# Raw float32 products on four 32-column strips in place of split fp32r products, in all layers

## The chip, the cores and the metric

The program runs on all 8 cores of one Trainium2 chip, and each core works for itself: the cores exchange nothing. The metric is the device time in microseconds of the slowest core. A core has TensorE (PE, with PEld for its weight loads), VectorE (DVE), ScalarE (ACT), GpSimd (POOL) and SyncE (SP), which here issues nearly all DMAs.

## What is computed

A decoder trunk of two layers over 512 tokens of width 1024, all in float32. Every sub-layer is wrapped in RMSNorm before and after:

```python
h = swiglu(rms_norm(x, g[0]), w_gate, w_up, w_down);  x = x + 0.5 * rms_norm(h, g[1])
m = sgu_mixer(...) if i % 2 == 0 else conv_mixer(...);  x = x + rms_norm(m, g[3])
h = swiglu(rms_norm(x, g[4]), w_gate2, w_up2, w_down2);  x = x + 0.5 * rms_norm(h, g[5])

swiglu:     (silu(h @ w_gate) * (h @ w_up)) @ w_down                 # 1024 -> 2816 -> 1024
sgu_mixer:  z = gelu(h @ w_in); u, v = split(z)                      # 1024 -> 2 x 2048
            v = layer_norm(v); mixed = tril(w_spatial[g]) @ v + b    # in chunks of 128 positions
            (u * mixed) @ w_out
conv_mixer: a, gate = split(h @ w_pw1); y = a * sigmoid(gate)        # 1024 -> 2 x 1024
            y = causal depthwise conv of width 31 + b
            silu(layer_norm(y)) @ w_pw2
```

That is six sub-layers, numbered q = 0 to 5 in the kernels: ffn, sgu, ffn, ffn, conv, ffn. They hold 168 pieces of weights of 128 x 2048 float32 (1 MB each).

## The kernel before

Each core owns 64 tokens. It also computes the tokens that they depend on: 192 slots (set AB) in sub-layer 0 and in the v half of sub-layer 1, 94 slots (M: 30 before the own 64) from there to the convolution, and the own 64 (L) behind it. So no core waits for another, and each reads all the weights.

Tokens are the stationary operand of TensorE, weights stream past it in blocks of 512 columns (`WIDE`), and results stand in PSUM with tokens on the partitions. float32 weights are not multiplied as they are: each piece is split into `w_hi` (ScalarE, function `hi`, L665; in the last sub-layer 384 columns by VectorE, L865) and `w_lo = w_raw - w_hi` (VectorE, `lo`, L869, some pieces or columns by GpSimd, L592), both of type fp32r. Activations are split likewise (`xs` at L687 and L889, `h_split` at L734 and L923). `products` (L1223 to L1229) then forms the sum of three fp32r products, x_hi w_hi + x_hi w_lo + x_lo w_hi, for a set of up to 128 tokens (PLAIN). For a set of 64 tokens (PACKED) the hi and lo rows stand side by side as 128 stationary columns, and two products do; the two halves of the result are then on different partitions and are added, by ScalarE (`lo_rows`, L702) and VectorE (`summed`, L903).

Within a sub-layer `in_step` runs over steps of 512 columns (256 of gate, 256 of up), each with 8 k-tiles in two pieces. ScalarE applies the function (L726), VectorE the product with the gate (L911, `h_plain`, `h_packed`), TensorE turns the result (L1312), and `out_step` multiplies by the second matrix. `output`, `turn_back` (L1376) and `residual` (L1011, the new `x_fm`) end the sub-layer; `squares` on GpSimd prepares the next one's norm. The convolution makes products with shifted inputs on VectorE (L1041), ScalarE (L744) and GpSimd (L642); TensorE adds most of them with an identity (L1388). Sums over channels are products with ones (L1394). The mix (L1327, L1328), the taps and these sums are products of plain float32 operands.

Pieces arrive in 8 raw slots, and in buffers that are free for a time; hi parts have 4 slots. The order on every engine is written out by hand (`split_in_step`, `due`).

Of the kernel before, what the change touches and what calls it, by code (L numbers as in the profile page):

```python
# [7 lines left out]
F32 = mybir.dt.float32  # L25
F32R = mybir.dt.float32r
# [3 lines left out]
P = 128  # L30
# [17 lines left out]
BEFORE = TAPS - 1  # L48
MID = BEFORE + OWN
A_SLOTS, B_SLOTS = P, OWN  # L50
SLOTS = A_SLOTS + B_SLOTS
# [3 lines left out]
PLAIN, PACKED = 0, 1  # L55
AB, M, L = "AB", "M", "L"
SETS = {AB: (PLAIN, PACKED), M: (PLAIN,), L: (PACKED,)}
ROWS = {(AB, PLAIN): A_SLOTS, (AB, PACKED): B_SLOTS, (M, PLAIN): MID, (L, PACKED): OWN}
TOKENS = {AB: slice(0, SLOTS), M: slice(0, MID), L: slice(BEFORE, MID)}

WIDTH = {AB: 2 * SLOTS, M: 2 * MID, L: 2 * OWN}
HI = {AB: slice(0, SLOTS), M: slice(0, MID), L: slice(0, OWN)}

# [4 lines left out]
RAW_SLOTS, HI_SLOTS = 8, 4  # L68
HALF = WIDE // 2

FFN_STEPS, SGU_STEPS, CONV_STEPS = 2 * D_FF // WIDE, 2 * SGU_DIM // WIDE, 2 * D_MODEL // WIDE
V_STEPS = SGU_STEPS // 2
SUBS = [("ffn", FFN_STEPS, FT // 2, AB, 0, 1), ("sgu", SGU_STEPS, ST // 2, M, 2, 3), ("ffn", FFN_STEPS, FT // 2, M, 4, 5),
        ("ffn", FFN_STEPS, FT // 2, M, 6, 7), ("conv", CONV_STEPS, KT // 2, L, 8, 9), ("ffn", FFN_STEPS, FT // 2, L, 10, 11)]
LAST = len(SUBS) - 1
SLAB_PIECES = 4
FIRST_PIECE = [sum(2 * n + m for _, n, m, *_ in SUBS[:q]) for q in range(len(SUBS) + 1)]
N_PIECES = FIRST_PIECE[-1]

def in_mode(q, s):

    return {0: AB, 1: AB if s < V_STEPS else M, 5: L}.get(q, M)

def out_mode(q):
    return SUBS[q][3]

def in_piece(q, s, half):
    return FIRST_PIECE[q] + 2 * s + half

def out_piece(q, j):
    return FIRST_PIECE[q] + 2 * SUBS[q][1] + j

END = N_PIECES - 1
SPARE_RAW = {
    "h_split": [(FIRST_PIECE[4] - 1, in_piece(LAST, 0, 1))],
    "operand": [(in_piece(1, SGU_STEPS - 1, 1), END)],
    "spatial": [(out_piece(1, 1), END)],
    "gain": [(FIRST_PIECE[2] - 1, in_piece(4, 0, 1)), (FIRST_PIECE[5] - 1, END)],
    "shift": [(FIRST_PIECE[2] - 1, in_piece(4, 0, 1)), (FIRST_PIECE[5] - 1, END)],
}
SPARE_HI = {"v_plain": [(FIRST_PIECE[4] - 1, END)], "v_packed": [(out_piece(1, 3), END)], "u": [(out_piece(1, 3), END)]}

def place_pieces(slots, spare):

    spans = {**{slot: [(None, END)] for slot in range(slots)}, **spare}
    last_in = dict.fromkeys(spans)
    placed = []
    for g in range(N_PIECES):
        free = []
        for n, place in enumerate(spans):
            for after, until in spans[place]:  # L120
                if g <= until and (after is None or after < g):
                    passed = max((p for p in (after, last_in[place]) if p is not None), default=-1)
                    free.append((passed, n, place))
        passed, _, place = min(free)
        last_in[place] = g
        placed.append((place, None if passed < 0 else passed))
    return placed

RAW_PLACED = place_pieces(RAW_SLOTS, SPARE_RAW)  # L130
HI_PLACED = place_pieces(HI_SLOTS, SPARE_HI)

AHEAD, AHEAD_LATE = 4, 7
LATE = in_piece(4, CONV_STEPS - 1, 1)

def due(g):

    last = g + (AHEAD if g < LATE else AHEAD_LATE)  # L140
    return [n for n in range(last if g != LATE else g + AHEAD, last + 1) if n < N_PIECES]

def split_in_step(q, s):

    first = in_piece(q, s, 0) - (q == LAST)
    return first, first + 1

TURN_LAG = 2  # L150
TURN_AFTER = (1, 3)

def split_in_out_step(q, j):
    return out_piece(q, j) - (q == LAST)

CONV_ON_POOL = (2, 5, 8, 9, 10, 11)
POOL_COLUMNS, VECTOR_HI_COLUMNS = 896, 384

def vector_hi_columns(g):

    return VECTOR_HI_COLUMNS if g >= FIRST_PIECE[LAST] + AHEAD_LATE else 0

def pool_columns(g):

    if g >= FIRST_PIECE[LAST]:
        return POOL_COLUMNS
    if g >= FIRST_PIECE[4]:
        return PIECE if g - FIRST_PIECE[4] in CONV_ON_POOL else 0
    return PIECE if g - 2 in FIRST_PIECE[1:] else 0

BACK_TILES = 2

def turns():

    uses = []
    for q, (kind, n_in, *_rest) in enumerate(SUBS):
        uses.append(("stat", q))
        uses += [("turn", q, s) for s in range(V_STEPS if kind == "sgu" else n_in)]
        uses += [("back", q, k) for k in range(0, KT, BACK_TILES)]
    return uses
# [3 lines left out]

ALTERNATING = [t for t in TURNS if t[0] != "back" or t[2] < 2 * BACK_TILES]

SUMMED_TAPS = (range(0, 13), range(0, 9))
SCALED_TAPS = (range(0), range(9, 19))
OWN_TAPS = (range(13, 21), range(19, 23))  # L200
POOL_TAPS = (range(21, TAPS), range(23, TAPS))
TAP_SLOTS = 4
HALF_TILES = KT // 2
EARLY_SUMMED = (2, 6)
EARLY_TAPS = (6, 12)
LATE_TAPS = (2, 7)
TAPS_BEFORE_SUMS = 2

def tap_order(h):  # L210

    own = [(w, j) for j in OWN_TAPS[h] for w in ("mul", "add")]
    products = [("product", j) for j in SUMMED_TAPS[h]]
    n = -(-len(products) // len(own))
    return [op for i, o in enumerate(own) for op in [o] + products[n * i:n * i + n]] + products[n * len(own):]

def sum_order():

    of_act = [(1, j) for j in SCALED_TAPS[1]]  # L220
    of_dve = [(h, j) for h in range(2) for j in SUMMED_TAPS[h]]
    order = of_dve[:EARLY_SUMMED[1]]
    for i, tap in enumerate(of_dve[EARLY_SUMMED[1]:]):
        order += [tap] + of_act[i:i + 1]
    return order

TAP_ORDER = [tap_order(h) for h in range(2)]
SUM_ORDER = sum_order()
FIRST_SUM = [next(tap for tap in SUM_ORDER if tap[0] == h) for h in range(2)]  # L230
LAST_SUM = [[tap for tap in SUM_ORDER if tap[0] == h][-1] for h in range(2)]

LATE_SUMMED = SUM_ORDER.index((1, [j for op, j in TAP_ORDER[1][:LATE_TAPS[1]] if op == "product"][-1])) + 1
# [29 lines left out]
def build_trunk(nc, x_in, params, spatial, causal, sgu_gain_shift, sgu_bias, weights, out):  # L263
    with ExitStack() as ctx:
# [7 lines left out]
        def sb(name, shape, dt=F32, at=None):  # L272
            n = 4 * int(np.prod(shape[1:]))
            return nc.alloc_sbuf_tensor_at(name, shape, dt, offset=region(n) if at is None else at)

        x_fm = sb("x_fm", [P, KT, SLOTS])
        operand_at = region(4 * (KT * WIDTH[AB] + KT * SLOTS))
        xs_flat = sb("xs", [P, KT * WIDTH[AB]], F32R, at=operand_at)
        sq_all = sb("sq", [P, KT, SLOTS], at=operand_at + 4 * KT * WIDTH[AB])  # L280
        sq_mid = sb("sq_mid", [P, KT, MID], at=operand_at + 4 * KT * WIDTH[M])

        mid_at = region(4 * (ST * WIDTH[M] + 3 * SGU_DIM))
        h_flat = sb("h_split", [P, FT * WIDTH[AB]], F32R, at=mid_at)
        g_split = sb("g_split", [P, ST, WIDTH[M]], F32R, at=mid_at)
        v_at = mid_at + 4 * ST * WIDTH[M]
        v = [sb("v_plain", [P, SGU_DIM], at=v_at), sb("v_packed", [B_SLOTS, SGU_DIM], at=v_at + 4 * SGU_DIM)]
        u = sb("u", [MID, SGU_DIM], at=v_at + 8 * SGU_DIM)
        assert FT * WIDTH[AB] <= ST * WIDTH[M] + 3 * SGU_DIM  # L290

        gain_at = region(2 * 4 * SGU_DIM)
        sgu_g = sb("sgu_g", [P, SGU_DIM], at=gain_at)
        sgu_shift = sb("sgu_shift", [P, SGU_DIM], at=gain_at + 4 * SGU_DIM)
        conv_in = sb("conv_in", [P, KT, MID], at=gain_at)
        conv_at = gain_at + 4 * KT * MID
        conv_y = sb("conv_y", [P, KT, OWN], at=conv_at)
        conv_pool = sb("conv_pool", [P, KT, OWN], at=conv_at + 2048)
        conv_sq = sb("conv_sq", [P, KT, OWN], at=conv_at + 4096)  # L300
        tap_own = sb("tap_own", [P, 2, HALF_TILES, OWN], at=mid_at + 4 * PIECE)
        tap_dve = sb("tap_dve", [P, TAP_SLOTS, HALF_TILES, OWN], at=conv_at + 6144)
        tap_pool = sb("tap_pool", [P, 2, HALF_TILES, OWN], at=conv_at + 10240)
        ln_sum = sb("ln_sum", [P, 2, OWN], at=conv_at + 12288)
        ln_root = sb("ln_root", [P, OWN], at=conv_at + 12800)
        ln_inv = sb("ln_inv", [P, OWN], at=conv_at + 13056)
        assert 4 * KT * MID + 13312 <= 2 * 4 * SGU_DIM

        plain_at = region(4 * 4 * HALF)  # L310
        act_plain = sb("act_plain", [P, 2, HALF], at=plain_at)
# [1220 lines left out]
```

## Time and profile before

| | us |
|---|---|
| median of 3 runs (731.19 to 733.71) | 732.05 |
| the profiled execution | 732.36 |
| its span on the slowest core (cores 721.7 to 730.6) | 730.6 |
| TensorE busy | 619.1 |
| VectorE busy | 583.2 |
| ScalarE busy | 433.3 |
| GpSimd busy | 234.3 |
| read from HBM | 180.10 MB, mean 247 GB/s |

Busy time of TensorE is the union of its records, and a record lasts beyond the start of the next, so the distance between starts tells more of its rate than the busy share does. [...]

### The profile page before, as it was taken

Reading aid. Unit: us, or ns where it says so; the run is one execution under the profiler, and the core shown is the slowest. Engines: PE = TensorE matmul, PEld = TensorE weight load, DVE = VectorE, ACT = ScalarE, POOL = GpSimd, SP = SyncE. Lnnn points to the kernel's source line nnn. Section 1 sums busy time; section 2 is a strip of 40 time slices with the busy share of each in tenths; the row PEclk is TensorE's granted clock in tenths of the full one; section 3 lists DMA queues with packets and bytes.
Section 4 is the critical chain, followed back from the end, with each engine's and each line's share of the span. In section 5 each row is a group of like instructions: output and inputs, shape, how many; then the busy total and the mean of one; then the engine's idle time right before and its main releaser. Section 6 shows DMA issues by size and latency. Waiting matters only on the chain. (4 is left out here: it accounts for less than half of the span.)

```text
span 730.6 us, 7006 instructions; the slowest of 8 cores (721.7 to 730.6 us)
## 1 busy us (share of the span) xinstructions
PE 619.1 (85%) x2564; PEld 450.2 (62%) x2564; DVE 583.2 (80%) x601; ACT 433.3 (59%) x477; POOL 234.3 (32%) x136
## 2 busy tenths in 40 slices
PE   3979999999999899899998999997862757765865
PEld 2767777888687566566665666664531645543653
DVE  5667666644868988699897899887899578999995
ACT  4476565544467746677784877865660378564451
POOL 3200000000540652300004100006899149777670
PEclk9989999999899999899999999998985579888786
DMA  8999655656277979999999999999930069789400
GB/s 204 316 325 334 246 193 210 229 193 228 98 230 234 311 218 316 335 338 338 340 320 339 339 340 342 327 336 328 342 138 0 1 211 309 253 267 283 172 0 14
DMA packets 28144, 180.80 MB, mean 247 GB/s; under 512 B 4176, under 2 KB 4432, under 8 KB 6864
## 3 DMA queue, kind: packets, MB, share of 16 engines
q1 hardware_dynamic: 27968, 180.19, 75.2%
q8 instruction: 20, 0.33, 0.2%
q10 hardware_dynamic: 144, 0.19, 0.1%
q14 instruction: 12, 0.10, 0.0%
HBM read 180.10 MB, written 0.26 MB: 247 GB/s over the span
## 5 line engine op out<-in xcount | busy, mean ns | idle before, releaser
L869 DVE TENSOR_TENSOR w_lo<-w_raw,w_hi 128x2048 fp32r<-128x2048 f32 (+1 forms) x94 | 213.0, 2274 | 57.6 <-ACT w_hi L665 57.1
L665 ACT ACTIVATE w_hi<-w_raw 128x2048 fp32r<-128x2048 f32 (+1 forms) x100 | 186.3, 1873 | 61.6 <-PE bank L1224 33.1
L592 POOL TENSOR_TENSOR w_lo<-w_raw,w_hi 128x896 fp32r<-128x896 f32 (+1 forms) x20 | 65.3, 3273 | 273.5 <-ACT w_hi L665 273.5
L1227 PE MATMUL bank<-w_hi,xs 128*94 128x512 f32 (+1 forms) x284 | 116.9, 412 | 14.3 <-DVE w_lo L880 13.5
L1228 PE MATMUL bank<-w_lo,xs 128*94 128x512 f32 (+1 forms) x296 | 119.1, 402 | 0.0
L1229 PE MATMUL bank<-w_hi,xs 128*94 128x512 f32 (+1 forms) x284 | 113.7, 400 | 0.0
L1223 PE MATMUL bank<-w_hi,xs 128*128 128x512 f32 x172 | 74.3, 432 | 6.2 <-DVE summed L903 4.8
L1224 PE MATMUL bank<-w_lo,xs 128*128 128x512 f32 x184 | 75.4, 410 | 0.0
L1227 PEld LDWEIGHTS bank<-w_hi,xs 128*94 128x94 f32 (+1 forms) x284 | 50.3, 177 | 32.1 <-issue 13.5
L1228 PEld LDWEIGHTS bank<-w_lo,xs 128*94 128x94 f32 (+1 forms) x296 | 52.6, 178 | 16.1 <-issue 0.6
L1229 PEld LDWEIGHTS bank<-w_hi,xs 128*94 128x94 f32 (+1 forms) x284 | 50.1, 177 | 17.3 <-issue 0.8
L726 ACT ACTIVATE act_plain<-bank,pre_inv 94x256 f32<-94x256 f32 (+1 forms) x37 | 17.4, 469 | 52.7 <-PE bank L1229 52.7
L1223 PEld LDWEIGHTS bank<-w_hi,xs 128*128 128x128 f32 x172 | 35.4, 206 | 16.8 <-DVE summed L903 6.7
L1224 PEld LDWEIGHTS bank<-w_lo,xs 128*128 128x128 f32 x184 | 37.0, 201 | 7.7
L1227 PE MATMUL bank<-w_hi,h_split 128*94 128x512 f32 (+1 forms) x104 | 41.0, 395 | 0.0
L1229 PE MATMUL bank<-w_hi,h_split 128*94 128x512 f32 (+1 forms) x104 | 40.7, 391 | 0.0
L1388 PE MATMUL bank<-tap_dve,ident 128*128 128x256 f32 x44 | 19.2, 547 | 23.5 <-DVE tap_dve L1041 23.5
L1228 PE MATMUL bank<-w_lo,h_split 128*94 128x512 f32 (+1 forms) x100 | 39.1, 391 | 0.0
L869 DVE TENSOR_TENSOR w_lo<-w_raw,w_hi_u 128x2048 fp32r<-128x2048 f32 (+1 forms) x15 | 33.5, 2232 | 1.5 <-ACT w_hi_u L665 1.3
L592 POOL TENSOR_TENSOR w_lo_shift<-w_raw_shift,w_hi 128x2048 fp32r<-128x2048 f32 (+1 forms) x2 | 7.3, 3630 | 83.8 <-ACT w_hi L665 83.8
L726 ACT ACTIVATE act_packed<-summed,pre_inv 64x256 f32<-64x256 f32 x22 | 11.0, 502 | 38.7 <-DVE summed L903 38.3
L1224 PE MATMUL bank<-w_lo,h_split 128*128 128x512 f32 x72 | 30.2, 420 | 0.0
(262 smaller groups left out, 1320.7 us busy)
## 6 DMA issues: line engine op xcount, KB each, us to landing
w_raw<-weights SPq DMA_DIRECT2D x129, 1024.0 KB, 12.4
w_raw_operand<-weights SPq DMA_DIRECT2D x10, 1024.0 KB, 15.5
w_raw_spatial<-weights SPq DMA_DIRECT2D x10, 1024.0 KB, 14.6
w_raw_gain<-weights SPq DMA_DIRECT2D x7, 1024.0 KB, 16.4
w_raw_shift<-weights SPq DMA_DIRECT2D x7, 1024.0 KB, 16.8
w_raw<-weights SPq DMA_DIRECT2D x16, 256.0 KB, 9.9
sgu_g<-sgu_gain_shift SPq DMA_DIRECT2D x1, 1024.0 KB, 23.3
sgu_shift<-sgu_gain_shift SPq DMA_DIRECT2D x1, 1024.0 KB, 26.7
```

The lines of the kernel that those rows point to most:

```text
L592: pool.tensor_tensor(rest(g)[:, at], raw(g)[:, at], rounded(g)[:, at].bitcast(F32), ALU.subtract).then_inc(pool_lo_done.now(g), 1)
L665: act.activation(rounded(g)[:, at], raw(g)[:, at], ACT.Copy).then_inc(hi_done.now(g), 1)
L726: act.activation(dst, src, func, scale=scale).then_inc(func_done.now((q, s, c)), 1)
L869: dve.tensor_tensor(rest(g)[:, at], raw(g)[:, at], rounded(g)[:, at].bitcast(F32), ALU.subtract).then_inc(lo_done.now(g), 1)
L1223: pe.matmul(dst, both, w_h, start=start, stop=False)
L1224: return pe.matmul(dst, both, w_l, start=False, stop=stop)
L1227: pe.matmul(dst, x_h, w_h, start=start, stop=False)
L1228: pe.matmul(dst, x_h, w_l, start=False, stop=False)
L1229: return pe.matmul(dst, x_l, w_h, start=False, stop=stop)
L1388: pe.matmul(bank[CONV_BANKS[h]][:, 0:HALF_TILES * OWN], ident[:], slots[:, n].rearrange("p k n -> p (k n)"), start=((h, j) == FIRST_SUM[h] ...
```

## The change

Nothing is split. The raw float32 weights and activations go to TensorE, and `w_hi`, `w_lo`, `lo_rows`, `summed` and all fp32r tiles are gone. Tokens are cut in bands of 32: six bands for 192 slots, three for 96 (30 tokens before the own ones become 32), two for the own 64. One band's 32 tokens fill 32 columns of the array. `in_tile` issues four products on the four strips: the same tokens, four different steps (a super of `SUPERS`), each writing to its own 32 partitions of one PSUM bank. In `out_tiles` the four strips hold four blocks of 256 output columns.

```diff
-BEFORE = TAPS - 1
-RAW_SLOTS, HI_SLOTS = 8, 4
+BEFORE = 32
+SLOTS = 192
+BAND = 32
+STRIPS = P // BAND
+ALL, M, L = (0, 1, 2, 3, 4, 5), (0, 1, 2), (1, 2)
+FFN_SUPERS = ((0, 1, 2, 3), (4, 5, 6, 7), (8, 9, 10))
+SUBS = [("ffn", [(n, ALL) for n in FFN_SUPERS], ALL, (3, 4, 4), 0, 1),
+        ("sgu", [((0, 1, 2, 3), ALL), ((4, 5, 6, 7), M)], M, (4, 4), 2, 3),
...
+        ("conv", [((0, 1, 2, 3), M)], L, (4,), 8, 9),
+        ("ffn", [(n, L) for n in FFN_SUPERS], L, (4, 3, 2, 1, 1), 10, 11)]
+RING = 14
+DVE_TAPS, ACT_TAPS, OWN_TAPS = range(0, 14), range(14, 22), range(22, TAPS)
...
-                pe.matmul(dst, x_h, w_h, start=start, stop=False)
-                pe.matmul(dst, x_h, w_l, start=False, stop=False)
-                return pe.matmul(dst, x_l, w_h, start=False, stop=stop)
...
+            def in_tile(q, n, half, j, band):
...
+                for g, s in enumerate(steps):
+                    piece = ("in", q, s, half)
...
+                    ins = pe.matmul(sums(phase, band)[strip(g), :], xs[:, k, tokens(band)], raw(piece)[:, j * WIDE:(j + 1) * WIDE],
+                                    start=(k == 0), stop=(k == KT - 1))
...
+            def out_tiles(q, j, band):
...
+                for kk in range(2):
+                    kt = 2 * j + kk
+                    for g in range(STRIPS):
+                        at = kk * D_MODEL + g * Y_WIDE
+                        ins = pe.matmul(sums(phase, band)[strip(g), 0:Y_WIDE], out_operand(q, kt, band), raw(piece)[:, at:at + Y_WIDE],
+                                        start=(kt == 0), stop=(kt == 2 * N_OUT[q] - 1))
...
+            def in_chunk(q, n, half, middle, after):
+                bands = SUBS[q][SUPERS][n][1]
+                for pos, band in enumerate(bands):
+                    for j in range(SLABS):
+                        in_tile(q, n, half, j, band)
...
+            def mean_square(q, band):
+                pe.wait_ge(*y_step.at((q, band, "ms")))
...
+                for g in range(STRIPS):
+                    ins = pe.matmul(square_root_column(("out", q), band)[strip(g)], same_token[:], y_ms[:, col(pos)], start=True, stop=True)
```

Pieces come into a ring of 14 slots in the order in which they are used. A chunk is four steps' pieces of one half of k; all bands pass over it before its slots come free. A channel's moments now lie on four strips, so `mean_square` adds them over the strips with a 0/1 matrix (`same_token`), for y and, as `v_moment`, for v. The gate, the product and the new x are made band by band. The mix runs by bands as well, with masked 32 x 32 blocks of w_spatial (`w_mix`), whose tables come by 68 small DMAs behind piece 18. In the convolution every operation works on all 8 channel tiles at once (512 columns), GpSimd has no part, and the order is: 14 taps as products of VectorE and 8 of ScalarE, added by TensorE, and 9 that VectorE multiplies and adds itself; then the sums over channels, one after the other.

## Rows read from the trace of the kernel before

**Rows 1.** The page's busy times, shares of the span and instructions.
```profile
PE 619.1 (85%) x2564; PEld 450.2 (62%) x2564; DVE 583.2 (80%) x601; ACT 433.3 (59%) x477; POOL 234.3 (32%) x136
```
**Rows 2.** Busy time by stage: window, length, engines, PEclk, DMA share, GB/s.
```profile
12.00:189.00 177.00, 171.40 (x745) 136.44 (x745) 115.38 (x128) 97.21 (x105) 15.56 (x7) 0.98 0.75 254
189.00:296.00 107.00, 100.21 (x423) 70.78 (x423) 89.02 (x87) 66.56 (x61) 43.29 (x22) 0.95 0.77 236
296.00:396.00 100.00, 97.08 (x431) 66.91 (x430) 86.36 (x78) 74.17 (x68) 10.58 (x6) 0.97 1.00 333
396.00:499.00 103.00, 96.42 (x430) 66.57 (x429) 90.01 (x78) 74.52 (x68) 10.08 (x6) 0.97 1.00 336
499.00:601.00 102.00, 67.40 (x244) 47.14 (x243) 81.96 (x107) 50.99 (x93) 71.01 (x48) 0.75 0.47 160
601.00:731.00 130.00, 86.41 (x304) 62.15 (x302) 117.52 (x122) 66.49 (x77) 81.30 (x34) 0.82 0.58 186
```
**Rows 3.** The chain of waits in the last stage: start, us, what.
```profile
634.46 1.49 ACT w_hi L665
...
636.82 0.68 DVE summed L903
637.69 1.42 DVE w_hi L865
639.27 2.92 issue
642.19 2.28 DVE h_packed L911
```
**Rows 4.** Groups of instructions on the page: the split of a piece.
```profile
L869 DVE TENSOR_TENSOR w_lo<-w_raw,w_hi 128x2048 fp32r<-128x2048 f32 (+1 forms) x94 | 213.0, 2274 | 57.6 <-ACT w_hi L665 57.1
L665 ACT ACTIVATE w_hi<-w_raw 128x2048 fp32r<-128x2048 f32 (+1 forms) x100 | 186.3, 1873 | 61.6 <-PE bank L1224 33.1
```
**Rows 5.** Timeline of TensorE at 332 us, fp32r: start, us, what.
```profile
332.68 0.39 PE L1227 MATMUL bank<-w_hi,xs 128*94 128x512 f32 x1
332.91 0.39 PE L1228 MATMUL bank<-w_lo_shift,xs 128*94 128x512 f32 x1
```
**Rows 6.** Timeline of TensorE in the float32 mix, 243 to 245 us.
```profile
243.13 0.39 PEld L1327 LDWEIGHTS bank<-v_plain,w_s 128*94 128x94 f32 x2
...
243.36 0.38 PE L1327 MATMUL bank<-v_plain,w_s 128*94 128x256 f32 x1
...
243.57 0.38 PE L1327 MATMUL bank<-v_plain,w_s 128*94 128x256 f32 x1
...
243.88 0.24 PEld L1328 LDWEIGHTS bank<-v_packed,w_s 64*94 64x94 f32 x2 [0.36 <-issue]
...
244.48 0.24 PEld L1327 LDWEIGHTS bank<-v_plain,w_s 128*94 128x94 f32 x2 [0.36 <-issue]
```
**Rows 7.** Timeline: three transposes, and two weight loads of 94 columns.
```profile
256.12 0.43 PE L1301 MATMUL bank<-ident,gated 94*128 94x94 f32 x3 [2.40 <-DVE gated L961]
...
187.18 0.24 PEld L1403 LDWEIGHTS bank<-ones,w_s 128*94 128x94 f32 x2
```
**Rows 8.** Groups of weight loads by form: busy us, mean ns.
```profile
L1228 PEld LDWEIGHTS bank<-w_lo,h_split 128*128 128x128 f32 x44 | 8.3, 188 | 1.6
...
L1291 PEld LDWEIGHTS bank<-ones,sq 128*64 128x64 f32 x4 | 0.4, 134 | 0.0
```
**Rows 9.** Timeline: the first product.
```profile
11.82 0.76 PE L1227 MATMUL bank<-w_hi,xs 128*128 128x512 f32 x1 [11.82 <-DVE w_lo L880]
```
**Rows 10.** Convolution taps by line: duration in ns, min/median/max, first and last start.
```profile
L1041 DVE TENSOR_TENSOR tap_own<-conv_in,par x12: 410/834/946, 521.6 to 571.3; 128x256 f32<-128x256 f32 x12
...
L744 ACT ACTIVATE tap_act<-conv_in,par x40: 332/333/350, 532.4 to 543.5; 128x64 f32<-128x64 f32 x40
```
**Rows 11.** The chain of waits: the second channel sum.
```profile
577.71 3.69 PE bank L1394 x16
```
**Rows 12.** Busy time of TensorE between 60 and 180 us, PEclk, DMA share, GB/s.
```profile
60.00:180.00 120.00, 120.00 (x527) 1.00 0.67 231
```

More of the change, by code:

```diff
@@ L78 @@
[L78 to L127, printed above, removed]
@@ L130 @@
[L130 to L155, printed above, removed]
@@ new lines, with stay_before, pairs @@
+STAYS = [(phase, band) for phase in BASE for band in bands_of(phase)]
+def stay_before(phase, band):
+    n = STAYS.index((phase, band))
+    same = [stay for stay in STAYS[:n] if bank_of(*stay) == bank_of(phase, band)]
+    return same[-1] if same else None
+def pairs(bands):
+    return [bands[n:n + 2] for n in range(0, len(bands), 2)]
+def turns():
+    found = []
+    for q, sub in enumerate(SUBS):
+        found.append(("stat", q))
+        if sub[KIND] == "ffn":
+            found += [("turn", q, n, pair) for n, (_, bands) in enumerate(sub[SUPERS]) for pair in pairs(bands)]
+        elif sub[KIND] == "sgu":
+            found += [("moment", 0), ("moment", 1)] + [("turn", q, 1, (band,)) for band in M]
+        else:
+            found += [("turn", q, 0, pair) for pair in pairs(M)] + [("taps",), ("channels", 0), ("channels", 1)]
+    return found
@@ L280, in build_trunk @@
[L280 to L288, printed above, removed]
@@ new lines, in build_trunk @@
+        y_scaled = Signal(sem("y_scaled"), out_bands)
+        act_tap = Signal(sem("act_tap"), ACT_TAPS)
+        conv_act = Signal(sem("conv_act"), ["squares"] + [("z", k) for k in range(KT)])
+        token_ready = Signal(sem("token_ready"), ["same"])
+        made = Signal(sem("made"), [e for e in in_bands if not is_kind(e[0][1], "sgu")])
+        pre_scaled = Signal(sem("pre_scaled"), range(len(SUBS)))
+        y_step = Signal(sem("y_step"), [(q, band, w) for q, band in out_bands for w in ("stats", "mv", "ms")])
@@ L559, in _ @@
+            for band in L:
+                sp.wait_ge(*x_step.at((LAST, band, "x")))
+                sp.dma_start(out[:, :, tokens(band - 1)], x_fm[:, :, tokens(band)]).then_inc(out_stored, 16)
+            sp.wait_ge(out_stored, 16 * len(L))
+        SGU_DMAS = STRIPS * (2 * len(ALL) + len(M) + 2)
         @block.gpsimd
@@ new lines, in squares @@
+            def squares(q, band):
+                at = tokens(band)
+                pool.wait_ge(*x_step.at((q - 1, band, "x")))
+                pool.wait_ge(*turn_done.at(("stat", q - 1)))
+                pool.tensor_tensor(sq[:, :, at], x_fm[:, :, at], x_fm[:, :, at], ALU.mult).then_inc(squared.now((q, band, "eight")), 1)
+                for n, before, word in ((4, "eight", "four"), (2, "four", "two"), (1, "two", "one")):
+                    pool.wait_ge(*squared.at((q, band, before)))
+                    pool.tensor_tensor(sq[:, 0:n, at], sq[:, 0:n, at], sq[:, n:2 * n, at], ALU.add).then_inc(squared.now((q, band, word)), 1)
@@ L653, in _ @@
+            pool.wait_ge(*masked.at(masked.events[-1]))
+            for q in range(1, len(SUBS)):
+                for band in SUBS[q - 1][OUT_BANDS]:
+                    squares(q, band)
         @block.scalar
@@ L1292, in sums_of_squares, with stat, turn @@
+            def stat(q):
+                use = ("stat", q)
+                wait_turn_bank(use)
+                bands = SUBS[q][SUPERS][0][1]
+                for pos, band in enumerate(bands):
+                    pe.wait_ge(*squared.at((q, band, "one") if q else (0, "one")))
+                    for g in range(STRIPS):
+                        ins = pe.matmul(turn_bank(use)[strip(g), col(pos)], sq[:, 0, tokens(band)], ones[:, 0:1], start=True, stop=True)
                 ins.then_inc(turn_done.now(use), 1)
-            def turn(q, s):
-                use = ("turn", q, s)
-                free_turn_bank(use)
+            def turn(use):
+                _, q, n, pair = use
+                wait_turn_bank(use)
@@ new lines, in channel_sums @@
+            def channel_sums(n):
+                use = ("channels", n)
+                wait_turn_bank(use)
+                pe.wait_ge(*(conv_act.at("squares") if n else conv_dve.at("sum")))
+                of = conv_sq if n else conv_y
+                for k in range(KT):
+                    ins = pe.matmul(turn_bank(use)[:, 0:OWN], ones[:], of[:, k, :], start=(k == 0), stop=(k == KT - 1))
+                ins.then_inc(turn_done.now(use), 1)
+            def in_chunk(q, n, half, middle, after):
+                bands = SUBS[q][SUPERS][n][1]
+                for pos, band in enumerate(bands):
+                    for j in range(SLABS):
+                        in_tile(q, n, half, j, band)
+                        if j == 1 and pos == 0:
+                            middle()
+                    after(pos)
```

1582 lines of the change are left out of this document (597 added, 985 removed), and 5 rows, old and new, of the table BASE.

## The prediction

> **What bounds the kernel now.** I read four views. The page's busy shares come first: TensorE is the busiest engine, VectorE is close behind it [rows 1]. Such shares are a mean over stages, so the busy times by stage come next, cut where each sub-layer's first write of x_fm starts: 0, 189, 296, 396, 499, 601 and 731 us [rows 2]. The reader is to see three regimes. In the first two stages TensorE streams almost without a gap and the transfers are at three quarters. In the third and fourth the DMA share is 1.00 at 333 to 336 GB/s: 33 MB of weights a stage set the time, TensorE just keeps up. In the last two neither is full: TensorE is busy for 67 of 102 and 86 of 130 us. The chain of waits says why: in the last stage it goes in a circle through VectorE's pieces of w_hi, its h_packed, "issue", ScalarE's w_hi and VectorE's summed [rows 3]. There the split of the weights is the bound. Over the span the splitting costs ScalarE 1.9 us and VectorE 2.3 us for a piece of 1 MB [rows 4]. The fifth stage holds the convolution, in which TensorE waits for single products of VectorE.
>
> **What TensorE does in both kernels.** Before, a block of 512 columns costs three fp32r products for up to 128 tokens, or two for 64 packed ones. [...] After, the operands are float32. How the chip does that is seen in the spatial mixing, which is float32 already: each product is two records with a weight load each, and the second stream starts 0.21 us after the first, which for 256 columns is two cycles a column; the second record's weight load runs under the first stream [rows 6]. So a 512-column float32 product is 2 x 0.427 = 0.853 us, four times an fp32r one. The change pays this with a quarter of the array for 32 tokens, and puts four such products on four strips of 32 columns. If the four run side by side, a group (four strips, one band, one k-tile) costs 2 x (0.427 + 0.014) = 0.88 us. In products of 512 columns, 96 tokens (three bands) then cost 3/4 x 4 = 3 fp32r products, as before; 192 tokens cost 6 instead of 5; 64 cost 2, as before. No column strip appears in the trace of before, so the whole forecast hangs on how far they overlap.
>
> **Groups.** Into the sub-layers: supers x 8 k-tiles x bands = 144, 72, 72, 72, 24, 48: 432. Out of them (256 columns a strip): k-tiles x bands = 132, 48, 66, 66, 16, 44: 372. The out group streams 2 x 0.227 = 0.45 us but holds eight loads and eight products. The shortest distance between records in the trace is 0.08 us (loads of 94 columns) to 0.09 (transposes) [rows 7], which would make it 0.64; the loads here have 32 columns, so 0.45 and 0.64 are the bounds, and I take 0.53, their middle. For the in group the same 8 x 0.08 fits under the stream. If a strip's next load can't start until the strip's other operand has been taken, a load is exposed once a group: loads take 0.188 and 0.134 us for 128 and 64 columns [rows 8], 0.84 ns a column, so 0.107 for 32: bound 0.96.
>
> **Small TensorE work.** A switch of the array's tiling shows as "issue" 0.36 us before the next load of the mix, and its two products take 0.60 us a pair in place of 0.43: 0.17 us a switch [rows 6]. A turn of h is up to four transposes at 0.093 and two switches: 0.7 us; a turn back of y 0.5; a mean-square or a band of the sums of squares is eight tiny strip records, 0.64 at most, 0.4 taken. Mixing is 22 groups of 256 columns, 0.53 each.
>
> **The sum by stage,** in us, groups + small work, against before [rows 2]:
> - First: start 12 (the first product is at 11.8 now [rows 9], behind 0.6 MB and a split; then it is behind 1.8 MB and no split) + 144 x 0.88 + 132 x 0.53 + 9 turns 6.3 + 6 bands back 5.6 + sums 2.4 = 223, against 189. Six bands pay for 192 tokens what five products did, and the third super uses three strips of four.
> - Second: 63.4 + 25.4 + mix 11.7 + 8.2 = 109, against 107. The normalisation of v (12 VectorE operations of 512 columns, some 0.7 each, 8.4) lies under the 16 groups (14 us) of u that follow the moments; without that cover it would cost those 8.
> - Third and fourth: 63.4 + 35.0 + 8.2 = 107 each, against 100 and 103. 33 pieces at 336 GB/s are 103 us: the transfers stay just below.
> - Fifth: 21.1 + 8.5 + 4.5 + convolution 35 = 69, against 102. The products are made on 512 columns: 32 VectorE operations; alone, 256 columns take 0.41 [rows 10], so with the same 0.15 fixed some 0.69, 22 us. The 0.83 median of now has GpSimd at work beside it; the change takes GpSimd out of the convolution. ScalarE's eight taps are 64 x 0.333 = 21 us beside it. Then two channel sums of 3.7 each, the time of one now [rows 11], and three VectorE passes, root and the first SiLUs: 13 together.
> - Last: 42.2 + 23.3 + 4.8 + tail 4 = 74, against 130. Ahead of it lie up to 14 pieces in the ring, loaded during the convolution; the other 19 need 59 us, so TensorE sets this stage. This is where the split's removal pays: w_hi, w_lo and summed are gone from the circle of [rows 3]; what is late next is TensorE itself.
>
> Total 688. Gate, product, new x and squares lie on ScalarE, VectorE and GpSimd under groups (a band's gate and product are 0.47 + 0.48 us against 7 us of groups). At the six ends the last band's moments, root, scale, turn and new x (three 256-column operations, 0.42 each) stand behind each other; TensorE has 3.5 us a band of the next sub-layer as cover, so I count 1.5 each, 9. SyncE gets 68 small table loads behind piece 18; the ring's 13 other pieces cover its issue time in the slow first stage, so nothing. The dense stages now run at a mean granted clock of 0.95 to 0.98 [rows 2]: 2% of some 600, 12. Span 709; the profiled run was 732.36 at a span of 730.6, 1.8 outside, and the median of the runs is 732.05. Forecast 711.
>
> [...] Between 60 and 180 us all eight cores stream without a gap and the granted clock is 1.00 [rows 12]. [...]
>
> **The rivals.**
> - In-order streams. The two records of a product go to the same strip, so the second waits for the first. If nothing passes it, the next strip's first record starts only with the second record of this one: two strips at a time. In [rows 6] records start strictly in order and a strip's second only as the first ends. [...] Price: in group 4 x 0.44 = 1.76, +380; out group 0.91, +141: 1232 us, slower than before. It decides from an in group of 0.93 on, when 21 us of slack are gone. [...]
> - Loads not hidden. Each strip pays its load between its streams: 2 x (0.427 + 0.107) = 1.07 and 2 x (0.213 + 0.107) = 0.64: +82 and +41, 834 us. [...] Against: in [rows 5, 6] every load runs under a stream.
> - Nothing overlaps, so that the strips do nothing: 8 x 0.44 and 8 x 0.227 a group, about 2330 us. Nothing in the trace excludes it.
>
> **How the numbers follow.** Full overlap 0.62, loads not hidden 0.18, in-order streams 0.17, none 0.03. In full overlap the bounds are -33 (out group 0.45) with the waits of 9 gone, 668, and +41 +35 (0.64 and 0.96), 787: that case's own range. About 0.3% is what a measurement here tells from no change. Of its 0.62, 0.44 are faster, 0.04 the same, 0.14 slower; the other cases are slower: 0.44, 0.04, 0.52. The range reaches to the second case with some spread, 668 to 870; the two that are left out hold 0.20.
>
> **What would show it.** Right: in the third stage four MATMUL records within a few tens of ns, then 0.43 us to the next four; the DMA share near 1.00 in the third and fourth stages; first stage 35 us longer, last 55 us shorter, fifth 33 shorter. Wrong: starts 0.2 us apart on average (in order), or pairs of loads with streams apart by 0.11 (loads); an out group above 0.64; the convolution above 40 us; a last stage that ends on DMA.

## The result, and the profile after

The changed kernel takes 663.62 us (median of 9 runs, 662.4 to 730.95) against 732.12 us beside it: a ratio of 0.907, 95% interval 0.905 to 0.908. The forecast was 711, the range 668 to 870: faster, as forecast, but by 69 us in place of 21, and just below the range. The profiled execution took 662.64 us with a span of 660.5. The ratios are of undisturbed executions alone: in some, such as the one of 730.95 us, the cores of one half of the chip are granted a lower clock (0.85 to 0.91, against 0.96 to 0.98 on the others) and take longer.

The page's busy times, against [rows 1], its granted clock (in tenths of full speed), and its transfers:

```profile
PE 612.4 (93%) x6952; PEld 257.0 (39%) x6952; DVE 103.4 (16%) x254; ACT 102.6 (16%) x227; POOL 50.5 (8%) x107
PEclk9989999999999999999999999999999979799998
GB/s 203 280 299 339 185 44 217 328 355 192 193 135 151 229 176 170 310 351 281 343 330 336 333 338 339 330 332 333 339 329 342 324 338 276 51 296 319 329 346 144
```

TensorE's records went from 2564 to 6952 while its busy time is nearly the same (619.1 and 612.4 us). VectorE fell from 583 to 103 us, ScalarE from 433 to 103. The kernel has one engine left that counts, and the transfers.

Busy time by stage, which answers to [rows 2] (window, length, PE, PEld, DVE, ACT, POOL, PEclk, DMA share, GB/s; the cuts are the first product of the next sub-layer):

```profile
151.00:214.00 63.00, 62.98 (x1132) 36.09 (x1130) 9.99 (x32) 6.17 (x13) 6.46 (x14) 1.00 0.53 172
214.00:310.00 96.00, 96.00 (x1230) 42.25 (x1226) 23.91 (x57) 15.86 (x24) 5.01 (x12) 1.00 0.78 251
310.00:406.00 96.00, 96.00 (x1140) 41.42 (x1132) 11.04 (x31) 12.08 (x24) 5.66 (x13) 1.00 1.00 335
406.00:502.00 96.00, 95.45 (x1124) 41.99 (x1119) 10.62 (x30) 12.08 (x24) 4.91 (x12) 1.00 0.99 334
502.00:579.00 77.00, 64.41 (x476) 27.64 (x465) 31.10 (x62) 29.43 (x90) 5.88 (x13) 0.89 0.78 261
579.00:660.50 81.50, 67.12 (x762) 27.51 (x762) 8.00 (x23) 9.56 (x18) 3.36 (x8) 0.97 0.84 286
```

| stage | before | forecast | after |
|---|---|---|---|
| first | 189 | 223 | 214 |
| second | 107 | 109 | 96 |
| third | 100 | 107 | 96 |
| fourth | 103 | 107 | 96 |
| fifth | 102 | 69 | 77 |
| last | 130 | 74 | 81.5 |
| not in a stage | | 21 | |

The stages before are cut at the first write of the new x. That comes 4 us ahead of the next sub-layer's first product in the first stage (189 and 193) and 1 in the second (296 and 297), so at one cut, the first product, the first stage grew by 21 us, not 25. At that cut the fifth stage fell from 102 to 76 us and the last from 128 to 81.

The chain of waits is now mostly TensorE (80% of the span). Pieces of it from the first stage and around the second stage's end (start, us, what):

```profile
78.00 34.46 PE bank L772 x312
112.46 0.59 PE bank L807 x4
...
306.48 1.75 PE bank L823 x32
308.24 0.37 PE bank L855 x2
...
312.62 0.17 PE bank L846 x8
...
321.89 0.18 PE bank L787 x23
```

32 records of `out_tiles` (L823), four groups, take 1.75 us: 0.437 a group. A turn of four transposes (L807) costs 0.59, a turn back (L855) 0.37, a mean-square (L846) 0.17, the sums of squares of three bands (L787) 0.18. The last stage ends otherwise:

```profile
613.78 3.65 PE bank L772 x24
...
619.00 31.63 DMA w_raw<-weights
650.76 1.10 PE bank L823 x16
```

There the chain goes over a transfer: the last pieces arrive late. All waits of TensorE for transfers (us in total, times, longest):

```profile
PE bank L772 <- DMA w_raw<-weights: 23.3, 6, 15.1
PE bank L823 <- DMA w_raw<-weights: 6.6, 8, 1.7
```

By stage these are 20.5 us in the first (15.1 before the first product, then 5.2 that end at 46 us), 2.5 in the fifth and 6.4 in the last.

### The profile page after: what moved, and what is told of

It is laid out like the page before. It is cut to its first block, busy times and chain, and to the rows that moved or that the text cites. A ratio compares the mean times of both kernels' runs of the same rounds, so it can differ in the third digit from the quotient of the medians.

```text
span 660.5 us, 15041 instructions; the slowest of 8 cores (645.4 to 660.5 us)
## 1 busy us (share of the span) xinstructions
PE 612.4 (93%) x6952; PEld 257.0 (39%) x6952; DVE 103.4 (16%) x254; ACT 102.6 (16%) x227; POOL 50.5 (8%) x107
## 4 chain that ended last, share of the span: by engine, by line
PE 80%; DMA 12%; SPq 5%; DVE 2%; ACT 1%; issue 1%; DVEq 0%
PE bank L772 51%; PE bank L823 21%; DMA w_raw<-weights 12%; SPq L403 4%; PE bank L889 3%; PE bank L807 2%; PE bank L879 1%; PE bank L855 1%; PE bank L899 1%; PE bank L798 0%; DVE add_x L624 0%; DVE x_fm L627 0%; SPq L407 0%; PE bank L846 0%; ACT y L527 0%
## 5 line engine op out<-in xcount | busy, mean ns | idle before, releaser
L772 PE MATMUL bank<-w_raw,xs 128*32 128x512 f32 x3232 | 385.9, 597 | 26.3 <-DMA w_raw<-weights 23.3
L772 PEld LDWEIGHTS bank<-w_raw,xs 128*32 128x32 f32 x3232 | 119.8, 111 | 261.0 <-issue 252.6
L823 PE MATMUL bank<-w_raw,h_fm 128*32 128x256 f32 x2464 | 141.8, 380 | 6.6 <-DMA w_raw<-weights 6.6
L823 PEld LDWEIGHTS bank<-w_raw,h_fm 128*32 128x32 f32 x2464 | 80.6, 110 | 59.9 <-issue 13.8
L593 DVE SCALAR_TENSOR_TENSOR h<-bank,pre_inv,gate 128x256 f32<-128x256 f32 (+1 forms) x45 | 21.7, 483 | 252.5 <-ACT gate L501 249.5
L501 ACT ACTIVATE gate<-bank,pre_inv 128x256 f32<-128x256 f32 (+1 forms) x45 | 21.3, 473 | 180.6 <-PE bank L772 180.6
L823 PE MATMUL bank<-w_raw,g_fm 128*32 128x256 f32 x384 | 21.4, 380 | 0.0
L455 POOL TENSOR_TENSOR sq<-sq 128x128 f32<-128x128 f32 (+2 forms) x51 | 18.0, 353 | 4.0
L889 PE MATMUL bank<-tap_dve,ident 128*128 128x512 f32 x28 | 15.5, 681 | 2.0 <-DVE tap_dve L714 2.0
L807 PEld LDWEIGHTS bank<-ident,h 128*128 128x128 f32 (+1 forms) x90 | 9.0, 140 | 18.4 <-issue 18.4
L537 ACT ACTIVATE tap_act<-conv_in,par 128x64 f32<-128x64 f32 x64 | 15.7, 333 | 1.5 <-PE bank L889 1.4
L807 PE MATMUL bank<-ident,h 128*128 128x128 f32 (+1 forms) x90 | 14.8, 280 | 0.7 <-DVE h L593 0.7
L823 PEld LDWEIGHTS bank<-w_raw,g_fm 128*32 128x32 f32 x384 | 12.1, 110 | 8.1 <-issue 0.5
L855 PE MATMUL bank<-ident,y 128*128 128x128 f32 x38 | 8.4, 304 | 3.6 <-ACT y L527 3.6
L823 PE MATMUL bank<-w_raw,z_fm 128*32 128x256 f32 x128 | 9.2, 457 | 2.5 <-ACT z_fm L572 2.5
```

What stands on the lines that cost most here:

```text
L455: pool.tensor_tensor(sq[:, 0:n, at], sq[:, 0:n, at], sq[:, n:2 * n, at], ALU.add).then_inc(squared.now((q, band, word)), 1)
L501: act.activation(gate[rows, i % 2, :], src[rows, 0:HALF], func, scale=scale).then_inc(func_done.now((phase, band)), 1)
L537: ins = act.activation(tap_act[:, n % TAP_SLOTS, k, :], conv_in[:, k, CONV_AT + j:CONV_AT + j + OWN], ACT.Copy, scale=dw[:, k, j:j + 1])
L593: dve.scalar_tensor_tensor(out=h[rows, i % 6, :], in0=sums(phase, band)[rows, HALF:], scalar=pre_inv[rows, col(pos)], in1=gate[rows, i % 2 ...
L772: ins = pe.matmul(sums(phase, band)[strip(g), :], xs[:, k, tokens(band)], raw(piece)[:, j * WIDE:(j + 1) * WIDE], start=(k == 0), stop=(k ...
L807: ins = pe.transpose(to[:, t, m, 0:many], h[0:rows, in_bands.index((phase, band)) % 6, m * P:(m + 1) * P], ident[0:rows, 0:rows])
```

## The experiments

**How strips overlap (e1).** A kernel of thirteen stretches of float32 products, each on its own lines:

```diff
+            # four strips 512
+            for k in range(16):
+                pe.matmul(*ops(0, 512, k), start=True, stop=True)
+                pe.matmul(*ops(1, 512, k), start=True, stop=True)
+                pe.matmul(*ops(2, 512, k), start=True, stop=True)
+                pe.matmul(*ops(3, 512, k), start=True, stop=True)
```

> Nothing of the trunk is computed: each core loads x and one piece and TensorE runs twelve stretches of float32 products, each stretch on lines of its own: the full array, one, two, three and four strips of 512 columns, four strips of 256, 128, 64 and 32 columns, four strips with two and with four products in a row on each, four strips with a 128 x 128 transpose behind each group, the full array again. Rival 'in order' (two strips at a time): two strips 1.28 to 1.71, four strips 1.71 or more. If weight loads are exposed: 1.07 for four. The floor of a record (load and stream): 256 columns 0.44 a group if there is none; at 128 columns 0.22 without a floor, 0.43 with one of 0.054; at 32 columns the floor alone: between 0.2 and 0.64 a group. With a transpose behind each group: 0.3 to 0.5 us more than without.

The timeline of TensorE in the stretch with four strips (one line for each strip, L241 to L244; start, us, what):

```profile
79.69 0.59 PE L241 MATMUL bank<-w,x_fm 128*32 128x512 f32 x1
79.72 0.59 PE L242 MATMUL bank<-w,x_fm 128*32 128x512 f32 x1
79.73 0.59 PE L243 MATMUL bank<-w,x_fm 128*32 128x512 f32 x1
79.73 0.59 PE L244 MATMUL bank<-w,x_fm 128*32 128x512 f32 x1
80.12 0.59 PE L241 MATMUL bank<-w,x_fm 128*32 128x512 f32 x1
...
80.15 0.59 PE L242 MATMUL bank<-w,x_fm 128*32 128x512 f32 x1
...
80.16 0.59 PE L243 MATMUL bank<-w,x_fm 128*32 128x512 f32 x1
...
80.16 0.59 PE L244 MATMUL bank<-w,x_fm 128*32 128x512 f32 x1
```

All four strips start within 0.04 us, and again 0.43 us later with the second record of the product. In the program both records of strip 0 stand ahead of the first of strip 1, so a strip takes records in while another one's stream runs. The first starts of the stretches, by line (duration min/median/max in ns, first and last start):

```profile
L229 PE MATMUL bank<-w,x_fm x32: 592/592/617, 32.0 to 45.4; 128*32 128x512 f32 x32
L232 PE MATMUL bank<-w,x_fm x32: 592/593/593, 45.8 to 59.1; 128*32 128x512 f32 x32
L241 PE MATMUL bank<-w,x_fm x32: 592/592/592, 73.3 to 86.6; 128*32 128x512 f32 x32
L247 PE MATMUL bank<-w,x_fm x48: 379/379/379, 87.0 to 97.1; 128*32 128x256 f32 x48
L253 PE MATMUL bank<-w,x_fm x64: 272/273/273, 97.3 to 104.2; 128*32 128x128 f32 x64
L259 PE MATMUL bank<-w,x_fm x64: 219/219/243, 104.3 to 110.1; 128*32 128x64 f32 x64
L281 PE MATMUL bank<-w,x_fm x8: 592/592/617, 132.1 to 153.5; 128*32 128x512 f32 x8
```

Sixteen turns of one, two, three or four strips last 13.4 to 13.8 us: 0.86 each, whatever the number of strips. Four strips of 256 columns take (97.3 - 87.0) / 24 = 0.43, of 128 columns 7.0 / 32 = 0.22.

At 64 columns the mean is 5.9 / 32 = 0.184, but it hides pauses. The timeline of one strip (L259) just behind the longest of them:

```profile
109.00 0.24 PE L261 MATMUL bank<-w,x_fm 128*32 128x64 f32 x1 [1.74 <-issue]
...
109.37 0.22 PE L259 MATMUL bank<-w,x_fm 128*32 128x64 f32 x1
...
109.43 0.22 PE L259 MATMUL bank<-w,x_fm 128*32 128x64 f32 x1
```

The strip starts a record every 0.055 us, so a turn of eight records takes 0.11, 0.014 a record, where my bound was 0.08. At 512 columns a strip starts a record every 0.43 us, 0.84 ns a column; at that pace the two streams of 64 columns are 0.11, so by this estimate a turn takes here too what its streams take. The rest of the 0.184 is time without a record, 1.74 us of it at once, that the profile puts down to "issue"; what the sequencer did in it is not shown. The stretch of 32 columns has such pauses too (1.93 and 2.43 us), and its mean, 7.3 / 32 = 0.23 a turn, says nothing of the array.

The first starts of a turn on strip 0 with two products in a row on each strip:

```profile
120.10 0.59 PE L271 MATMUL bank<-w,x_fm 128*32 128x512 f32 x1
...
121.81 0.59 PE L271 MATMUL bank<-w,x_fm 128*32 128x512 f32 x1
...
123.53 0.59 PE L271 MATMUL bank<-w,x_fm 128*32 128x512 f32 x1
```

**Where the gain comes from (e2, and e6 beside the changed kernel).** The kernel before without its split: all products take the rounded halves of the first four pieces, every piece is still transferred and waited for.

```diff
-            return w_hi[HI_PLACED[g][0]]
+            return w_hi[g % SLAB_PIECES]
...
-            return [done.at(g) for done in (lo_done, pool_lo_done) if g in done.count]
+            return [loaded(g)]
...
             def hi(g):
+                return
...
             def lo(g):
+                return
...
-                w_h, w_l = rounded(g)[:, at], rest(g)[:, at]
+                w_h = w_l = rounded(g)[:, at]
```

> The kernel before with its weight split left out: the products take the rounded halves of the first four pieces for all pieces, every piece is still transferred and waited for, and no hi or lo part of a later piece is made. TensorE has the same products. Theory 'the gain is the removed split': the first four stages change little (176 to 189, 100 to 107, 98, 98 to 100 us), the fifth falls to about 90 and the last from 130 to about 85, in all 640 to 660 us, about what the changed kernel takes (663.6), so strips themselves bring nothing but the right to leave the split out. Rival 'the strips bring speed of their own': this kernel stays above 700 us.

> The kernel before with its weight split left out (the products take the rounded halves of the first four pieces), beside the changed kernel on one chip. Theory 'the gain is the removed split': 648 to 655 us, 8 to 16 us less than the changed kernel, because its first stage has five products where the strips do six, and its convolution is the longer one. Rival 'the strips bring speed of their own': longer than the changed kernel.

The changed kernel beside it:

> The changed kernel as it is, as the base for the three other kernels of this comparison on one chip. Both theories: 0.907 of the kernel before (0.905 to 0.908 so far), 662 to 666 us where the granted clock of the first stages is 1.00. Where it is granted 0.81 in the first stages, as in e4_ring_16, these last 214 / 0.81 = 264 us at most and the whole some 700 us.

651.19 us in e2, 650.63 in e6, against 661.62 for the changed kernel and 730.26 for the one before on the chip of e6. The removal of the weight split alone is worth 80 us, more than the whole change. All else that changes along (strips and bands, a ring of 14 slots, another order and convolution) brings none of it, and together costs 11; no run takes these parts one by one. In the profile of e2 the writes of the new x begin at 180, 282, 382, 482 and 562 us and the span is 650:

```profile
L1015 DVE SCALAR_TENSOR_TENSOR x_fm<-bank,half_gain,x_fm x8: 405/414/418, 179.7 to 185.0; 128x192 f32<-128x192 f32 x8
...
L1015 DVE SCALAR_TENSOR_TENSOR x_fm<-bank,half_gain,x_fm x8: 304/309/318, 481.7 to 485.4; 128x94 f32<-128x94 f32 x8
...
L1015 DVE SCALAR_TENSOR_TENSOR x_fm<-bank,par,x_fm x8: 272/278/285, 562.3 to 565.6; 128x64 f32<-128x64 f32 x8
```

Stage by stage that is 180, 102, 101, 100, 81 and 88. The next sub-layer's first product comes at 184 here and at 214 with the strips: the first stage is the changed kernel's whole disadvantage, 30 us. Some 10 of them are not the arrays' work but weights that come later: TensorE waits 20.5 us for transfers in the changed kernel's first stage and 10.7 for its first operands in e2's. From there to the end it takes 660.5 - 214 = 446.5 against 650 - 184 = 466, so it gains 20 of it back. This kernel is no rival in practice: it computes with wrong weights, and without lo parts the products lose what the split is for; it still splits the activations and adds the two halves of packed products. It only tells what the split costs.

**What transfers cost (e3).**

```diff
-            for n in range(len(FIRST_SLABS), len(PIECES)):
+            for n in range(len(FIRST_SLABS), RING):
```

The products of all later pieces take what lies in the ring; the tables of the mix are issued behind piece 13 in place of 18.

> The changed kernel with only the first 14 pieces transferred; all later products take what lies in the ring. Everything else is as it was. Theory 'TensorE sets stages one to four, transfers the last one': 643 to 650 us (13 to 20 less than 663.6): the last stage falls from 81.5 to about 71 and the fifth by 3, the others stay. Rival 'transfers set the third and fourth too (share 1.00)': 610 to 630 us.

674.5 us, where the kernel before took 747.0: a chip with a lower granted clock (about 0.94 on most cores; see below). So I compare single cores of equal clock. Six cores in its executions were granted 0.984 or more, with a median span of 639 us (633.9 to 641.3); in e5 it is 650.5 us for nine such cores, in the first comparison 652.5 for nine. That is 12 to 14 us less, at the low edge of the 13 to 20 expected, and speaks against 610 to 630; as a comparison of whole runs e3 is inconclusive.

**Two more slots in the ring (e4, e7, e9, e12).** The 21.75 KB a partition of tables of the mix are dead from the third sub-layer on; two more slots fit in. e4 and e7 are one program.

```diff
+EXTRA_AT = PLACE[("out", 1, 4)]
...
+                if n == EXTRA_AT:
+                    sp.wait_ge(*mixed.at(M[-1]))
```

> The changed kernel with two more slots of the ring from the fifth piece of the second sub-layer's second matrix on, in the place of the mix's tables, which are dead then. If the last stage is set by transfers because only 10 of its 33 pieces are ahead when it starts, two more pieces of 3.1 us each take 5 to 9 us off: 655 to 659 us. If it is set by anything else, 663 to 664.

> The changed kernel with two more slots of the ring from the fifth piece of the second sub-layer's second matrix on. Against the changed kernel on the same chip: 5 to 9 us less if transfers set the last stage, 12 of its 33 pieces being ahead in place of 10; no difference if they don't.

e4's executions, on the chip of e3, run from 708.9 to 739.9 us (median 725.8), too wide a scatter to read. e7 took 685.3 against 661.6: 24 us slower than the changed kernel, not 5 to 9 faster. SyncE issues 14 pieces ahead, so it came to the wait for the mix (L906) long before the mix was done, and every later transfer stood behind it. Its waits, first in e7, then in e12, which has the same wait at a later piece (see below):

```profile
SPq L434 <- PE bank L906: 30.2, 1, 30.2
```

```profile
SPq L434 <- PE bank L906: 8.2, 1, 8.2
```

The page of e7 shows the dip (the 17th slice, at 280 us), and the third and fourth stages then start with less ahead. Of the 24 us, 14 stand between cores of equal clock (granted 0.978 to 0.983: median span 668.0 in e7, 654.1 in e5); the rest is a lower clock on the slowest cores of e7 (0.955 on that of its profile), whose cause is not shown:

```profile
GB/s 217 279 312 328 135 39 279 345 250 187 187 250 166 90 243 124 2 300 330 346 341 344 326 328 344 340 341 339 326 340 342 336 341 325 196 291 321 338 282 17
```

e9 and e12 are one program, with the same wait at the piece at which SyncE stands when the mix ends:

```diff
-EXTRA_AT = PLACE[("out", 1, 4)]
+EXTRA_AT = PLACE[("out", 1, 0)] + RING
```

> The changed kernel with two more slots as in e7, but added 14 pieces behind the second matrix of the second sub-layer, where SyncE arrives only when the mix is nearly done, so that its wait for the mix holds up no transfer. Theory 'e7 lost its time to that wait on SyncE': the dip of the transfers in the second stage is gone. Theory 'transfers set the last stage': 5 to 9 us less than the changed kernel (661.6 on the last chip), 653 to 657. Rival 'more ahead doesn't help': the same as the changed kernel.

> The changed kernel with two more slots from the third sub-layer on (as e9). In e9 the granted clock was 0.81 over most of the first 400 us and hid what the ring does. At the full clock, if transfers set the last stage: 5 to 9 us less than the changed kernel beside it. If the ring's depth doesn't matter: the same.

> The changed kernel as it is, beside e12 on one chip: 659 to 666 us where the first stages are granted the full clock, some 716 where they are granted 0.81.

e9 took 714.9 us against 716.7 for the changed kernel beside it (e11), both on a chip with the low clock (0.87 to 0.90 on most cores), where the ring's effect doesn't show clearly. e12 took 653.47 us, e13 661.56: 8.1 us less, as expected of the transfers, and the ratio to the kernel before is 0.892 (0.891 to 0.894) against 0.904 (0.902 to 0.905). Its transfers have no dip at the mix, and the hole in the convolution (slice 35: 74 GB/s in e13) is at 206:

```profile
GB/s 207 281 297 343 180 43 168 334 355 225 212 102 159 257 142 168 308 340 342 340 337 333 333 339 335 336 338 320 344 335 342 341 311 353 206 278 310 342 279 17
```

TensorE's waits for transfers in `out_tiles`, on core 4 of e13 and on core 4 of e12:

```profile
PE bank L823 <- DMA w_raw<-weights: 6.3, 5, 1.7
```

```profile
PE bank L850 <- DMA w_raw<-weights: 3.1, 3, 1.4
```

So transfers do delay the last stage, and this version beats both kernels.

**Eleven slots (e10), and the changed kernel beside it (e11).**

```diff
-RING = 14
+RING = 11
```

> The changed kernel with 11 slots in the ring in place of 14. Theory 'transfers set the last stage': three pieces fewer are ahead of it, 3 x 3.1 = 9 us more there, and the fifth stage starts with less, so 670 to 680 us. If the ring's depth doesn't matter: 661 to 664.

> The changed kernel as it is, as the base for e9 and e10 on one chip: 0.904 to 0.907 of the kernel before where the first stages are granted the full clock.

740.0 us against 716.7, some 23 us more, with granted clocks that differ from core to core in both. Single cores of nearly full clock say the same: 665.2 and 671.1 us at 0.987 and 0.978, against 642.0 and 650.5 at 0.987 and 0.979 in e11, 21 to 23 us. The sign is as expected and the size isn't: the sum had 9 us for the last stage and a little for the fifth. Where the rest is lost is not shown.

**GpSimd in the convolution (e8).**

```diff
+                    for n in range(24):
+                        pool.wait_ge(junk_done, n + 1)
+                        pool.tensor_tensor(junk[:], junk[:], junk[:], ALU.mult).then_inc(junk_done, 1)
```

> The changed kernel with 24 products of 128 x 512 elements made by GpSimd for nothing during the convolution. Before, VectorE's 256-column taps took 0.41 us at best and 0.83 in the median with GpSimd at work. Theory 'GpSimd slows VectorE': the taps of 512 columns rise from 0.69 to 1.2 us or more while GpSimd works, and the convolution (35 us) takes 8 to 16 us more; as transfers go on in that time, the whole rises by less, 3 to 12 us. Rival 'VectorE is not touched': taps stay at 0.69 and the time at that of the changed kernel.

679.8 us, 18 more than the 661.6 beside it. VectorE's taps by line, first in the changed kernel, then in e8 (ns, min/median/max):

```profile
L714 DVE TENSOR_TENSOR tap_dve<-conv_in,par x14: 683/684/692, 533.3 to 549.8; 128x512 f32<-128x512 f32 x14
```

```profile
L725 DVE TENSOR_TENSOR tap_dve<-conv_in,par x14: 677/1522/1525, 533.4 to 568.4; 128x512 f32<-128x512 f32 x14
```

One that stands beside GpSimd's work lasts 1.52 us in place of 0.68. The taps end 18.6 us later, and all of that comes out at the end of the kernel; my 3 to 12 had transfers covering a part. The kernel before, in whose convolution GpSimd made taps, shows a similar ratio: 0.83 in the median and 0.41 at best for 256 columns [rows 10].

**The granted clock.** In e3, e4, e9, e10 and e11 strips ran on chips that gave them less. Busy time by window of e11, core 0 (behind the engines stand the granted clock, the DMA share and GB/s):

```profile
60.00:120.00 60.00, 60.00 (x452) 17.47 (x444) 3.87 (x8) 5.58 (x11) 9.58 (x24) 0.81 0.61 176
...
320.00:420.00 100.00, 100.00 (x978) 38.73 (x973) 10.46 (x30) 11.03 (x21) 5.69 (x12) 0.81 0.82 274
420.00:520.00 100.00, 100.00 (x1146) 42.29 (x1143) 11.05 (x31) 12.07 (x24) 5.48 (x12) 0.98 0.95 324
```

TensorE was busy all of the time from 60 to 520 us; before that it had waited 3.8 us for a transfer. From 120 to 320 us the granted clock was 0.82 and then 0.91. It is not one level for a chip: two cores in one execution of e11 were granted 0.987 and 0.979 and were done in 642.0 and 650.5 us. The changed kernel took 716.7 us there and the kernel before 748.35: a ratio of 0.957 (0.954 to 0.961) in place of 0.907. The kernel of e2 took 651.2 us on the chip of e3, where the kernel before took 747.0, and 650.6 on the chip of e5. What decides which chip or core gets less is not shown. Float32 on four strips took 8% more on a low chip, the kernel before 2% more, and the fp32r products without their split no more.

## Why the prediction was right in its main mechanism and wrong in its size

- **Full overlap of the strips** (0.62) is what happens: e1 shows 0.86 for one strip and for four. That decides against the in-order rival, with a limit: with four products in a row on a strip the rival is right, at twice the time (7.0 us a turn in place of 3.4); with two (1.72 for eight) it is not yet. The exposed loads (0.18) are refuted: loads of 0.11 us run under the streams.
- **The in group, 0.88:** 0.86. Of 432 groups, 9 us too many. No run shows the 0.014 us that the sum adds to each stream: in e1 a strip's next record starts 0.43 us after the last, its load included. Nor does a run count the "two cycles a column": measured are 0.84 ns a column of a float32 record (0.43 us for 512) and 0.45 of an fp32r one (0.23 us, [rows 5]), so a float32 product of 0.86 us took 3.7 times an fp32r one, where I had four.
- **The out group, 0.53, is the step that failed.** The term was the middle between the pure stream and "a record can't be issued faster than the shortest distance seen". That distance, 0.08, is no limit for strips: e1 has a record every 0.014 us at 64 columns. An out group takes what its streams take, 0.43 in e1 and 0.44 here, even below my lower bound of 0.45; with the mix it is 394 groups x 0.093 = 37 us too many.
- **Small work on TensorE:** the turn 0.59 for 0.7, the turn back 0.37 for 0.5, the mean-square 0.17 for 0.4, the sums of squares of three bands 0.18 for 1.2. The turns, turns back, mean-squares and sums on the chain come to some 22 us, where the sum has 48: some 25 too many, for the same reason. Tiny records were priced at 0.05 to 0.08 and cost about 0.02.
- **Waits and clock, 21 us that stand in no stage:** mostly not needed. The ends of the first four sub-layers are covered; TensorE's waits for VectorE and ScalarE there (L772 and L855) are 4.2 us at the end of the fifth and 2.5 in the tail, which had a term of its own. The clock in the dense stages is 1.00, where the kernel before had 0.95 to 0.98 [rows 2] in stages that also had gaps. The low end of the range, 668, lies above the result because it was built of the out group and the nine of waits alone, and left the small work and the clock as they were.
- **What went the other way, and hid part of the error.** The first stage had 12 us for its start; TensorE waited 20.5 us for transfers in it. The last two stages were 143 us by the sum and are 158.5: 8.9 us are waits for transfers, and in the convolution and behind it (533 to 579 us) the granted clock is 0.81 to 0.83, which no term had. The terms above are nearly 90 us too many and the span is 48.5 us shorter, so the forecast was nearer than its terms; some 20 us of that I can't assign.
- **The first stage 35 us longer, the fifth 33 and the last 55 shorter:** 21 longer at one cut, 26 and 47 shorter. The dearer first stage has the mechanism that was named, six bands for five products, and late weights beside it.
- **"Up to 14 pieces lie ahead of the last stage, so TensorE sets it"** failed too. While the convolution runs, four of the 14 slots hold the second matrix of that sub-layer, so 10 are ahead; the other 23 at 3.1 us are 71 us from 576 on, 647, and the last products start at 650.8. The ring of 16 (e12), 8.1 us less, bears it out. The convolution itself was sized well: 35 forecast, 532.7 to 566 measured, a tap of 512 columns 0.684 us for 0.69. (The fixed 0.15 in that is near what VectorE's sums and products show before: 0.408 us for 256 columns at L923, 0.676 for 512 at L958, so 0.14.)
- **Small loads of tables cost nothing:** right. They leave 44 GB/s in one slice, and no wait on TensorE there.
- **"The split's removal pays in the last stage":** right, and e2 gives its size: 42 us there, 21 in the fifth, 9 in the first. The expectation that strips are an equal trade of 3 fp32r products for 96 tokens holds too, nearly: for four blocks of 512 columns three groups of 0.86 are 2.58 us, twelve fp32r products at 0.23 are 2.76.
- **The granted clock,** for which I had no rival: the dense stages have 1.00 on the chips of the first comparison, e5 and e13, but 0.81 in long stretches on others (e11, core 0: from 60 to 120 us and from 320 to 420). What [rows 12] showed for fp32r on one chip did not hold for float32 on all. A forecast for another chip would have needed it as a rival, at 717 us; the clock was back at 0.98 from 420 us on.

## What to carry to other kernels

Ask first what the side engines do only to feed TensorE: here the work that went away (80 us) was worth more than all that came in its place (-11 us), and an equally fast raw product was enough to collect it. In e1 four column strips ran a group in the time of one (0.86 us) where successive products changed the strip; two in a row on one cost nothing (1.72 us for eight), and four in a row took twice the time (7.0 us in place of 3.4). And a wait put on the queue that issues the transfers must stand at the piece where that queue will be when the event comes, not earlier: 24 us slower against 8 us faster for the same two slots.

## What the runs showed of the hardware that I had not expected

- In e1 a record on four strips (load of 32 columns and stream of 64) started every 0.014 us, and at 512 columns the four strips' records started within 0.04 us. Long rows of records of 64 and 32 columns were broken by pauses of 1.74 to 2.43 us that the profile calls "issue".
- Two float32 products in a row on a strip held nothing up, 1.72 us for eight, as without; with four in a row sixteen took 7.0 in place of 3.4.
- A VectorE product of 512 columns took 1.52 us beside GpSimd's and 0.68 without; GpSimd's own took 1.37.
- The same program was granted 1.00 in its dense stages on one chip and 0.81 to 0.91 from 60 to 420 us on another, and took 661.6 us (e5) and 716.7 (e11); the fp32r kernel without its split took 651 us on two chips, one of them low.
